# Paged decode attention: wider gathers, all rotary keys by gather, and gathers issued when their buffer is free

## Chip, cores and metric

One NeuronCore of a Trainium2 chip runs the whole program. The metric is the device time of one launch in microseconds (us), lower is better. Engines are named as in the profile: PE (matrix multiply), PEld (its weight loads), DVE (vector), ACT (scalar), POOL (GpSimd), SP (the sync engine, which here only issues DMAs).

## The reference, cut to what matters

One inference step of a one-layer decoder. It has a prompt part (1024 tokens) and a sample part: 8 sequences with 8 new tokens each and 4096 past tokens whose keys lie in a paged cache. The part that the change touches is the latent attention of the sample part:

```python
def one_seq(args):                       # one of the 8 sequences; 32 pages of 128 keys
    pt, ql, qr, cn, kn = args
    ckv = jnp.concatenate([cache_ckv[layer, pt].reshape(past, KV_LORA), cn], axis=0)   # 4096 x 256
    kr = jnp.concatenate([cache_kr[layer, pt].reshape(past, ROPE_DIM), kn], axis=0)    # 4096 x 32
    return _latent_attention(ql[None], qr[None], ckv[None], kr[None], q_pos, k_pos)[0]
# _latent_attention: scores = q_lat.ckv + q_rope.kr, masked softmax over the keys, then p.ckv
```

`pt` is a row of `page_table`, so the 32 MB of latents (`cache_ckv`) and 4 MB of rotary keys (`cache_kr`) that are read lie at pages known only at run time. All is float32.

## The kernel before, in words

The program is a row of blocks, and all engines meet between two blocks. The blocks of interest are `cross_prompt` (347 to 422 us of the trace, cross-attention of the prompt, during which the first decode keys are fetched), `decode_attention` (422 to 638 us), and `cross_decode` and `merge` behind it.

`decode_attention` works on 64 *groups* of 512 keys (four pages), eight to a sequence. A group of latents lies in a buffer as 128 partitions with four neighbouring keys in each (4 KB a partition). A *step* takes four groups; a sequence has an even step (n = 0, 8, 16, ...) and an odd step (n = 4, 12, ...). In a step:

- PE computes the scores of the step's four groups (line 1572: 64 matmuls in 128 passes with the 32-row tiles; line 1582: the rotary part; lines 1588 and 1589: the new tokens, in odd steps alone). An even step scores in two halves, with transposes between (lines 1547, 1556, 1598).
- PE then transposes the probabilities of groups that are two steps old (line 1598) and multiplies them with their latents (`values`, line 1614). The even step's value work is two *pairs* of groups with a transpose between; that of the odd step is also two pairs. `pv_done` counts the groups whose latents are no longer needed.
- DVE turns keys two groups at a time with 32x32 transposes (line 1068 latents, line 1077 rotary keys; `keys_done` counts pairs) and moves scores out of PSUM (line 1743, `keep_scores`). ACT takes exponentials and copies the transposed probabilities (line 1678).
- POOL issues one indirect DMA for each group of latents (line 1093, `gather_pages`): 128 row numbers, 4 KB from each row. There are 19 buffers; 19 gathers are issued in `cross_prompt`, 45 here. Before a gather POOL waits until the scores of its step are done, or five eighths of them (`mostly_scored`, line 1575), and until the buffer is free (`pv_done`, line 1847). Behind each four latent gathers it issues two rotary gathers of 512 B a row (line 1112), which serve the even groups.
- SP loads the rotary keys of the odd groups: it reads four page numbers into registers and issues four DMAs of 16 KB for each group (line 1104, 128 in all). Behind them in SP's queue stand the query loads of each sequence (line 1084), memory keys for `cross_decode` (line 1414), and blocks of `x` for `merge` (line 1419), which go into latent buffers once these are used for the last time (`x_free`, line 1457).

Row numbers are made in `cross_prompt`: one DMA copies the page table to all partitions (line 1157), and four DVE instructions (line 1357) make 32 * page + row within the page.

## Time and profile before

| | us |
|---|---|
| median of the runs shown (3) | 1426.12 |
| lowest, highest | 1425.38, 1431.34 |
| span of the profiled execution | 1420.3 |

The profiled execution has no total of its own beside its span here; the runs shown are other executions of the same program. A time on a row of the trace is counted from the start of the span. PE is busy for 96% of the span (1366.0 us), DVE for 60%, ACT for 37%, POOL for 17%. "Busy" PE is not PE at its peak: the lengths of matmuls are modelled, so the same work can take a short or a long stretch, and the start times are what to compare.

### The profile page before, as it was taken

To read this page: it belongs to the slowest core of one execution; us is meant where nothing else is said; L and a number is where in the kernel's file an instruction comes from. 1 tells how busy PE (TensorE), PEld (TensorE's weight loads), DVE (VectorE), ACT (ScalarE), POOL (GpSimd) and SP (SyncE) were. 2 spreads that over 40 slices of the span, in tenths; PEclk is the share of its full clock that TensorE was granted. 3 is DMA by queue.
4 is the path that set the end of the run, shared out by engine and by line. 5 is a ranking of instruction groups with operands and counts; after the bars stand their busy time and mean duration, and the time that the engine had idled before them with its cause. 6 is when DMAs were issued, how large, how long until landed. Compare 5 with 4: busy or idle time off the path is not lost.

```text
span 1420.3 us, 27840 instructions
## 1 busy us (share of the span) xinstructions
PE 1366.0 (96%) x11072; PEld 1198.0 (84%) x11072; DVE 851.7 (60%) x1672; ACT 519.4 (37%) x1105; POOL 247.6 (17%) x193
## 2 busy tenths in 40 slices
PE   7999989999988999998999999999999999999997
PEld 7999977766756565566999999999999999999885
DVE  3385358887676556546575857744444455568655
ACT  4221457666361322236333234434333342123100
POOL 3110037775542444401000000000000000000000
PEclk9999999999999999999999999999999999999999
DMA  6643020001372647668122131133333327452722
GB/s 237 201 151 104 1 89 1 1 1 40 127 262 65 199 150 232 217 253 316 46 55 82 45 91 46 45 99 101 110 98 101 119 91 267 159 200 75 267 89 75
DMA packets 108437, 174.36 MB, mean 123 GB/s; under 512 B 14002, under 2 KB 77298, under 8 KB 107028
## 3 DMA queue, kind: packets, MB, share of 16 engines
q1 hardware_dynamic: 98068, 136.92, 29.5%
q0 software_dynamic: 10240, 35.66, 7.7%
q8 instruction: 88, 1.44, 0.4%
q14 instruction: 41, 0.34, 0.1%
HBM read 138.49 MB, written 34.06 MB: 121 GB/s over the span
## 4 chain that ended last, share of the span: by engine, by line
PE 53%; DVE 0%; issue 0%; ACT 0%; DVEq 0%
PE ps L2501 36%; PE ps L2532 10%; PE ps L2566 6%; PE ps L2552 0%; DVE p_h L2874 0%; DVE p_h L2877 0%; DVE p_stats L2861 0%; DVE p_h L2857 0%; PE ps L2542 0%; DVE p_mv L2868 0%; ACT p_rt L2649 0%; DVE p_rs L2872 0%; DVE p_stats L2866 0%; DVE p_stats L2865 0%; DVE p_ve L2870 0%
## 5 line engine op out<-in xcount | busy, mean ns | idle before, releaser
L2501 PE MATMUL ps<-p_x,p_w 128*128 128x272 f32 x4032 | 506.7, 289 | 1.1 <-PEq L2032 0.7
L2501 PEld LDWEIGHTS ps<-p_x,p_w 128*128 128x128 f32 x4032 | 506.4, 188 | 1.4 <-issue 1.4
L2532 PE MATMUL ps<-p_uh,p_w 128*128 128x352 f32 (+1 forms) x576 | 141.9, 327 | 0.0
L1023 POOL TENSOR_SCALAR p_pr<-p_pr,p_rec 128x896 f32<-128x896 f32 (+3 forms) x64 | 112.6, 1769 | 133.0 <-DVE p_rec L987 132.7
L2751 DVE TENSOR_TENSOR p_w<-p_sum,p_w 128x512 fp32r<-128x512 f32 x94 | 65.0, 691 | 117.7 <-ACT p_w L1959 117.6
L1959 ACT ACTIVATE p_w<-p_wr 128x512 fp32r<-128x512 f32 x96 | 60.1, 627 | 131.4 <-PE ps L2532 76.0
L1572 PE MATMUL ps<-p_kT,p_q_rows 32*64 32x256 f32 x2048 | 90.7, 416 | 13.8 <-issue 9.2
L2532 PEld LDWEIGHTS ps<-p_uh,p_w 128*128 128x128 f32 x576 | 101.8, 188 | 0.0
L2532 PE MATMUL ps<-p_ul,p_w 128*128 128x352 f32 (+1 forms) x288 | 94.3, 328 | 0.0
L1572 PEld LDWEIGHTS ps<-p_kT,p_q_rows 32*64 32x64 f32 x2048 | 60.0, 144 | 40.7 <-issue 34.0
L2751 DVE TENSOR_TENSOR p_w<-p_wr,p_w 128x512 fp32r<-128x512 f32 x95 | 65.6, 690 | 38.0 <-ACT p_w L1959 37.4
L1068 DVE STREAM_TRANSPOSE p_kT<-p_rawc 128x1024 f32<-128x1024 f32 x64 | 77.0, 1228 | 12.3 <-DMA p_rawc<-cache_ckv,p_rows 11.6
L1093 POOL DMA_INDIRECT p_rawc<-cache_ckv,p_rows x64 | 65.2, 1018 | 108.6 <-issue 37.4
L1743 DVE CUSTOM_DVE_ANT_0 p_sc<-ps,p_zero 128x256 f32<-128x256 f32 x64 | 23.3, 421 | 72.5 <-PE ps L1582 42.8
L1959 ACT ACTIVATE p_w<-p_sum 128x512 fp32r<-128x512 f32 x96 | 59.8, 623 | 17.8 <-PE ps L2501 11.9
L1614 PE MATMUL ps<-p_rawc,p_pt 128*64 128x256 f32 x512 | 62.7, 385 | 2.9 <-ACT p_pt L1678 2.7
L1614 PEld LDWEIGHTS ps<-p_rawc,p_pt 128*64 128x64 f32 x512 | 34.7, 136 | 25.2 <-issue 5.0
L1678 ACT ACTIVATE p_pt<-ps 128x512 f32<-128x512 f32 x28 | 16.7, 597 | 103.0 <-DMA p_wr<-w_in 56.5
L2532 PEld LDWEIGHTS ps<-p_ul,p_w 128*128 128x128 f32 x288 | 54.1, 188 | 0.0
L933 ACT ACTIVATE p_pr<-ps,p_nmax 128x896 f32<-128x896 f32 (+3 forms) x64 | 47.4, 741 | 15.1 <-DVE p_nmax L981 14.3
L981 DVE TENSOR_REDUCE p_nmax<-ps 128x1 f32<-128x896 f32 (+3 forms) x64 | 48.5, 758 | 2.2
L2585 ACT ACTIVATE p_slots<-p_slots 128x544 f32<-128x544 f32 x36 | 23.8, 661 | 70.5 <-PE ps L2501 70.5
(340 smaller groups left out, 2459.8 us busy)
## 6 DMA issues: line engine op xcount, KB each, us to landing
p_wr<-w_in SPq DMA_DIRECT2D x48, 512.0 KB, 3.6
g_kept<-p_slots SPq DMA_DIRECT2D x48, 272.0 KB, 2.5
p_ring<-g_kept SPq DMA_DIRECT2D x16, 544.0 KB, 5.1
p_x<-x_kept SPq DMA_DIRECT2D x6, 1088.0 KB, 8.1
t_kept<-p_t_raw SPq DMA_DIRECT2D x16, 272.0 KB, 2.4
p_x<-t_kept SPq DMA_DIRECT2D x4, 1088.0 KB, 9.3
p_gy<-g_kept SPq DMA_DIRECT2D x8, 544.0 KB, 6.2
p_xs<-x_prompt SPq DMA_DIRECT2D x8, 512.0 KB, 4.2
```

The costliest lines, as they stand in the source:

```text
L933: nc.scalar.activation(pr[:, n % PR, 0:w], src[:, 0:w], ACT.Exp, bias=nmax[:, n % PR:n % PR + 1], accum_out=tot[:, n % PR:n % PR + 1]).the ...
L981: dve.tensor_reduce(nmax[:, n % PR:n % PR + 1], src[:, 0:w], AX, ALU.max, negate=True).then_inc(maxed, 1)
L1023: nc.gpsimd.tensor_scalar(pr[:, n % PR, 0:w], pr[:, n % PR, 0:w], rec[:, n % PR:n % PR + 1], None, ALU.mult).then_inc(normed, 1)
L1068: return dve.transpose(e["kT"][:, key_slot(n)].rearrange("p a d w -> p (a d w)"), e["raw_c"][:, s].rearrange("p a c -> p (a c)"))
L1093: nc.gpsimd.indirect_dma_start(e["raw_c"][:, n % NAT, :, :].rearrange("p a c -> p (a c)"), None, rows_in, bass.IndirectOffsetOnAxis(e["row ...
L1572: last = pe.matmul(cols(i, f), q_rows[rows, b % 2, d, :], kT[rows, x:x + S, 2 * f:2 * f + 2, d, :], start=(d == 0), stop=False, tile_posit ...
L1614: last = pe.matmul(ps[e * R:(e + 1) * R, to, 0:KVL], held[:, n % 2, f, e * R:(e + 1) * R], raw_c[:, n % NAT, 2 * e + f, :], start=(g == 0 ...
L1959: nc.scalar.activation(e["w"][:, q % NW, 0], w_source(e, q), ACT.Copy).then_inc(e["w_hi"], 1)
L2501: last = pe.matmul(ps[:, lo + z, 0:PW], w[:, q % NW, part, t, :], v[:, t, z * PW:(z + 1) * PW], start=(i in STARTS and t == 0 and n == 0), ...
L2532: last = pe.matmul(ps[:, BANK_OF[g % 8], 0:tn], w[:, q % NW, part, t, :], v[:, t0:t0 + tn], start=(t == 0 and z == 0), stop=(t == KH - 1 a ...
L2566: last = pe.matmul(ps[0:r, 2 * (i % 2) + half, :], v, o[t][:, half * BANK:(half + 1) * BANK], start=(t == 0 and q == 0), stop=(t == KT - 1 ...
L2751: dve.tensor_tensor(w[:, q % NW, 1], w_source(e, q), f32(w[:, q % NW, 0]), ALU.subtract).then_inc(w_lo, 1)
```

## The change

Latents and rotary keys are gathered with eight neighbouring keys a row, so that one gather brings 1024 keys (a *half*, h = 0 to 31: two groups, 8 KB a partition of latents, 1 KB of rotary keys). There are 10 buffers of halves for the latents (20 groups, before 19) and 4 for the rotary keys. All rotary keys come by gather; SP's 128 loads go. POOL no longer waits for scores: it waits for `pv_done` of the half that used the buffer (both groups), issues the latent gather, waits for `keys_done` of the rotary buffer, and issues the rotary gather, one h after the other. Row numbers come from eight small DMAs of the page table (element by element, 16 partitions each) and one DVE instruction. In every step from the third on, DVE turns the first of two key pairs ahead of `keep_scores` (before: in odd steps only). The buffers are rotated by two, and the order in which `x` blocks are loaded early is changed to fit.

```diff
-S, LAG, AHEAD, NAT, NSC, RAWR, IN_FLIGHT = 4, G, 6, G + 11, G + 4, 8, 4
+S, LAG, AHEAD, NSC, IN_FLIGHT = 4, G, 6, G + 4, 4
+ROWK, NH, NAT, RAWR = 8, NG // 2, 10, 4
+RPP = PAGE // ROWK
...
+def raw_slot(h):
+    return (h + NAT - 2) % NAT
...
-def gather_pages(nc, a, e, n):
-    x = n - IN_FLIGHT
+def gather_pages(nc, a, e, h):
+    x = h - IN_FLIGHT
     if x >= 0:
-        nc.gpsimd.wait_ge(e["raw_in"][x % NAT], 16 * (x // NAT + 1))
-    rows_in = a["cache_ckv"].rearrange("o n (p a) c -> (o n p) (a c)", a=4)
+        nc.gpsimd.wait_ge(e["raw_in"][raw_slot(x)], 16 * (x // NAT + 1))
+    rows_in = a["cache_ckv"].rearrange("o n (p a) c -> (o n p) (a c)", a=ROWK)
...
-def load_rotary(sp, a, e, regs, n):          # four DMAs of 16 KB from registers: removed
...
# cross_prompt, SP
-            sp.dma_start(e["pages"][:, :], a["page_table"].rearrange("(o b) n -> o (b n)", o=1)
-                         .broadcast_to((P, DECB * NPAGES))).then_inc(pages_in, 16)
+            for j in range(ROWK):
+                src = a["page_table"].rearrange("b (q j) -> j (b q)", j=ROWK)[j:j + 1, :].broadcast_to([RPP, NH])
+                sp.dma_start(e["rows"][RPP * j:RPP * (j + 1), :], src, allow_slow_non_contiguous=True).then_inc(pages_in, 16)
...
# cross_prompt, DVE
-            dve.wait_ge(pages_in, 32)
-            for j in range(4):  # four tensor_scalar on 32 partitions each
+            dve.wait_ge(pages_in, 16 * (ROWK + 1))
+            dve.tensor_scalar(e["rows"][:, :], e["rows"][:, :], float(RPP), e["row_in"][:, :], ALU.mult, ALU.add
+                              ).then_inc(rows_done, 1)
...
-X_EARLY = [(B11, 0), (B11, 1), (T1, 1), (T2, 1), (B21, 0)]
+X_EARLY = [(T2, 1), (B21, 0), (B11, 0), (B11, 1), (T1, 1)]
...
# decode_attention, DVE
-                early_keys = keys_at(n)[:1] if n % G == S and n > S else []
+                early_keys = keys_at(n)[:1] if n > S else []
...
# decode_attention, POOL
-            for n in range(-S, NG, S):
-                for x in range(n + G, n + G + S):
-                    if NAT <= x < NG:
-                        pool.wait_ge(mostly_scored if n % G else scored, n // S + 1)
-                        pool.wait_ge(pv_done, x - NAT + 1)
-                        gather_pages(nc, a, e, x)
-                for x in range(n + AHEAD + S, n + AHEAD + 2 * S, 2):
-                    if RAWR <= x < NG:
-                        pool.wait_ge(keys_done, (x - RAWR) // 2 + 1)
-                        gather_rotary(nc, a, e, x)
+            def fetch(h):
+                if NAT <= h < NH:
+                    pool.wait_ge(pv_done, 2 * (h - NAT) + 2)
+                    gather_pages(nc, a, e, h)
+                if RAWR <= h < NH:
+                    pool.wait_ge(keys_done, h - RAWR + 1)
+                    gather_rotary(nc, a, e, h)
+            fetch(RAWR)
+            for h in range(RAWR + 1, NH):
+                fetch(h)
```

## Rows read from the trace of the kernel before

**Rows 1.** Page, first line: span and instructions.
```profile
span 1420.3 us, 27840 instructions
```

**Rows 2.** Timeline of PE (start, length, engine, line, operation, count, idle before), last undisturbed sequence.
```profile
602.62 2.41 PE L1572 MATMUL ps<-p_kT,p_q_rows 32*64 32x256 f32 x64
...
614.26 3.71 PE L1572 MATMUL ps<-p_kT,p_q_rows 32*64 32x256 f32 x128
...
618.96 0.74 PE L1598 MATMUL ps<-ident,p_sc 128*128 128x128 f32 x4
...
623.24 0.24 PE L1547 MATMUL ps<-ident,p_sn 64*64 64x64 f32 x1
```

**Rows 3.** Timeline of PE, sequences in the middle of the stage.
```profile
464.84 3.84 PE L1572 MATMUL ps<-p_kT,p_q_rows 32*64 32x256 f32 x64
...
493.25 2.55 PE L1572 MATMUL ps<-p_kT,p_q_rows 32*64 32x256 f32 x40
...
497.05 0.24 PE L1547 MATMUL ps<-ident,p_sn 64*64 64x64 f32 x1
...
506.35 1.70 PE L1572 MATMUL ps<-p_kT,p_q_rows 32*64 32x256 f32 x28
...
515.91 0.75 PE L1598 MATMUL ps<-ident,p_sc 128*128 128x128 f32 x4
...
521.36 3.86 PE L1572 MATMUL ps<-p_kT,p_q_rows 32*64 32x256 f32 x64
```

**Rows 4.** Timeline of PE's weight loads where PE stands still in the scores.
```profile
508.87 0.13 PEld L1572 LDWEIGHTS ps<-p_kT,p_q_rows 32*64 32x64 f32 x1 [1.27 <-issue]
...
510.29 3.96 PEld L1572 LDWEIGHTS ps<-p_kT,p_q_rows 32*64 32x64 f32 x96 [0.59 <-issue]
...
524.09 0.67 PEld L1572 LDWEIGHTS ps<-p_kT,p_q_rows 32*64 32x64 f32 x23 [0.54 <-issue]
...
593.15 2.49 PEld L1572 LDWEIGHTS ps<-p_kT,p_q_rows 32*64 32x64 f32 x96 [0.60 <-issue]
```

**Rows 5.** Timeline of POOL: the last gather of three bursts.
```profile
508.34 1.03 POOL L1112 DMA_INDIRECT p_rawr<-cache_kr,p_rows  x1 [0.30 <-issue]
...
522.49 1.03 POOL L1112 DMA_INDIRECT p_rawr<-cache_kr,p_rows  x1 [0.30 <-issue]
...
602.42 1.03 POOL L1112 DMA_INDIRECT p_rawr<-cache_kr,p_rows  x1 [0.30 <-issue]
```

**Rows 6.** Windows (us, busy and count of each engine, PEclk, DMA share, GB/s).
```profile
511.00:512.00 1.00, 1.00 (x32) 1.00 (x24) 0.90 (x2) 0.00 (x0) 0.00 (x0) 0.50 0.24 72
...
615.00:618.00 3.00, 3.00 (x124) 2.60 (x112) 0.00 (x0) 0.00 (x0) 0.00 (x0) 1.00 0.95 398
```

**Rows 7.** One line's instructions: POOL's gathers of latents and of rotary keys (ns).
```profile
L1093 POOL DMA_INDIRECT p_rawc<-cache_ckv,p_rows x64: 1008/1014/1107, 380.1 to 601.1; - x64
...
L1112 POOL DMA_INDIRECT p_rawr<-cache_kr,p_rows x32: 1015/1026/1242, 370.7 to 602.4; - x32
```

**Rows 8.** Timeline of ACT and DVE: what waited around the odd and even scores.
```profile
518.84 0.60 ACT L1678 ACTIVATE p_pt<-ps 128x512 f32<-128x512 f32 x1 [12.68 <-DMA p_wr<-w_in]
...
528.94 0.42 DVE L1743 CUSTOM_DVE_ANT_0 p_sc<-ps,p_zero 128x256 f32<-128x256 f32 x1 [4.97 <-PE ps L1582]
```

**Rows 9.** One line's DMAs: `conv_w`, 512 single elements each; issue in ns, landing in us.
```profile
L2055 SPq DMA_DIRECT2D p_cw<-conv_w x3: 456/2550/3122, 642.5 to 645.6; - x3
...
DMA to landing us min/median/max: 6.9/7.2/7.2
```

**Rows 10.** Timeline of DVE in the block before the decode: row numbers and next work.
```profile
363.49 4.62 DVE L1357 TENSOR_SCALAR p_rows<-p_pages,p_row_in 32x64 int32<-32x64 int32 x4
375.56 1.29 DVE L1362 COPY p_qlat<-ps 128x512 f32<-128x512 f32 x2 [7.45 <-PE ps L1218]
```

**Rows 11.** Page, part 3: the DMA queue of instructions (packets, MB, share).
```profile
q8 instruction: 88, 1.44, 0.4%
```

**Rows 12.** Timeline of ACT: first use of an early loaded `x` block.
```profile
648.91 2.02 ACT L1427 ACTIVATE p_x<-p_x 128x2176 fp32r<-128x2176 f32 x1
```

More of the change, by code:

```diff
@@ L1061, in key_slot @@
     return (n + S) % (2 * S)
+def raw_slot(h):
+    return (h + NAT - 2) % NAT
 def turn_key_group(dve, e, n):
[L1066 to L1067 removed]
+    h, part = n // 2, slice(n % 2 * 4, n % 2 * 4 + 4)
+    dve.wait_ge(e["raw_in"][raw_slot(h)], 16 * (h // NAT + 1))
     return dve.transpose(e["kT"][:, key_slot(n)].rearrange("p a d w -> p (a d w)"),
[L1069 removed]
+                         e["raw_c"][:, raw_slot(h), part].rearrange("p a c -> p (a c)"))
 def turn_rotary(dve, e, n):
[L1074 to L1078 removed]
+    h = n // 2
+    dve.wait_ge(e["raw_r_in"][h % RAWR], 16 * (h // RAWR + 1))
+    x = key_slot(n)
+    return dve.transpose(e["rT"][:, x:x + 2].rearrange("p x a w -> p (x a w)"), e["raw_r"][:, h % RAWR, :])
 def load_queries(sp, k, e, b):
@@ L1168, in _ @@
                                  qlat[32 * z:32 * (z + 1), t, :, :]).then_inc(q_stored, 16)
-            for n in range(1, RAWR, 2):
-                load_rotary(sp, a, e, regs, n)
             sp.wait_ge(q_stored, 16 * 4 * CT)
@@ L1353, in _ @@
                 dve.tensor_copy(mkv[:, 0, j, :], ps[:, KV_BANK[0][j], :]).then_inc(kv_kept, 1)
-            dve.wait_ge(pages_in, 32)
-            for j in range(4):
-                part = slice(32 * j, 32 * (j + 1))
-                last = dve.tensor_scalar(e["rows"][part, :], e["pages"][part, :].rearrange("p (n z) -> p n z", z=4)[:, :, j],
-                                         32.0, e["row_in"][part, :], ALU.mult, ALU.add)
-            last.then_inc(rows_done, 1)
+            dve.wait_ge(pages_in, 16 * (ROWK + 1))
+            dve.tensor_scalar(e["rows"][:, :], e["rows"][:, :], float(RPP), e["row_in"][:, :], ALU.mult, ALU.add
+                              ).then_inc(rows_done, 1)
             dve.wait_ge(lat_done, 1)
@@ L1459, in x_free @@
         lo = x_at + X_AT[blk, part] * X_BLOCK
-        assert e["raw_r_end"] <= lo and lo + X_BLOCK <= e["end"] + 16 * NAT * KVL
+        size = 4 * ROWK * KVL
+        assert e["raw_r_end"] <= lo and lo + X_BLOCK <= e["end"] + NAT * size
         lo -= e["end"]
-        slots = range(max(lo, 0) // (16 * KVL), (lo + X_BLOCK - 1) // (16 * KVL) + 1)
-        return max(max(n for n in range(NG) if n % NAT == s) for s in slots) + 1
+        slots = range(max(lo, 0) // size, (lo + X_BLOCK - 1) // size + 1)
+        return 2 * max(max(h for h in range(NH) if raw_slot(h) == s) for s in slots) + 2
     late["x_free"] = x_free
@@ L1517, in _ @@
         def _(sp):
-            regs = [sp.alloc_register(f"page{j}") for j in range(4)]
-            for n in range(RAWR + 1, NG, 2):
-                sp.wait_ge(keys_done, (n - RAWR) // 2 + 1)
-                load_rotary(sp, a, e, regs, n)
-                b = n // G
-                if n % G == 3 and b >= 2:
-                    sp.wait_ge(scored, (b - 1) * G // S)
-                    load_queries(sp, k, e, b)
-                b, late_by = divmod(n - (NG - G - 3), 6)
-                if 0 <= b < KV_EARLY and not late_by:
-                    load_mem(sp, a, late["kv"][:, b], b, k["kv_early"][b])
+            for b in range(2, DECB):
+                sp.wait_ge(scored, (b - 1) * G // S)
+                load_queries(sp, k, e, b)
+                if b >= DECB - KV_EARLY:
+                    x = b - (DECB - KV_EARLY)
+                    sp.wait_ge(keys_done, NH - 9 + 3 * x)
+                    load_mem(sp, a, late["kv"][:, x], x, k["kv_early"][x])
             mid = list(range(KV_EARLY, KV_EARLY + KV_MID))
             for blk, part in X_EARLY:
-                if mid and late["x_free"](blk, part) > NG - LAG:
+                if mid and late["x_free"](blk, part) >= NG - LAG:
                     sp.wait_ge(scored, NG // S)
@@ L1597, in turn_probs @@
                 for w in range(4):
-                    last = pe.transpose(ps[:, probs_at(p)[0], w * P:(w + 1) * P], sc[:, (p + w // 2) % NSC, w % 2:HK:2],
+                    last = pe.transpose(ps[:, probs_at(p)[0], w * P:(w + 1) * P],
+                                        sc[:, (p + w // 2) % NSC, w % 2:HK:2],
                                         k["ident"][:, :])
```

55 lines of the change are left out of this document (18 added, 37 removed).

## The prediction

> **What bounds the kernel now.** The page comes first: span 1420.3 us [rows 1], and PE busy nearly all of it. Then the timeline of PE over the decode, because equal work must take equal time there. The last sequence whose scores meet almost no gather starts its even step at 602.62, its odd step at 614.26, and ends at 623.24: 20.62 us [rows 2]. The five sequences before start at 464.84 and so on up to 602.62: 137.78 / 5 = 27.56 us each [rows 2, 3]. The excess is 6.94 us a sequence, 34.7 us in five. One of them in parts [rows 2, 3]: first half of the even scores 493.25 to 497.05, 3.80 against 2.41, +1.4; the rest of the even step 9.30 against 9.23, nothing; odd scores 506.35 to 515.91, 9.56 against 4.70, +4.9; odd values 515.91 to 521.36, 5.45 against 4.28, +1.2.
>
> Nothing in the program holds PE in those scores: its weight loads stop for 0.5 to 1.3 us at a time and the releaser is "issue", no semaphore [rows 4]. So I looked at what else runs then. In POOL's timeline the last gather of the burst ends at 509.37 and PE takes up speed at 510.29, 0.92 later; in the next even step 523.52 and 524.09, 0.57 later [rows 4, 5]. The stretches of the other sequences have the same pair. Where POOL issues just one gather near the start of scores (602.42) the half costs 2.41 us in place of 3.8 [rows 2, 5]. Where the DMA engines are 95% busy with SP's large loads and POOL does nothing, PE runs 128 passes in 3.71 us [rows 2, 6]. I read this as: while POOL works on indirect DMAs, PE receives instructions slowly; values (few instructions for their time) hide it, scores (the densest stretch) don't. I have not shown this, only lined it up.
>
> Two followers. After the odd stall the granted clock is 0.50 of full speed, the 1.2 GHz level [rows 6]; PE had been idle in the stall, and the same 96 weight loads take 3.96 us; at full clock 2.49 [rows 4]: 1.5 us, seen in three of the five sequences. And with POOL busy during the odd step's tail, ACT starts on PE's transposes of 515.91 to 516.66 only at 518.84, though it had no other work [rows 3, 8]; PE's second pair of values waits for that. This is the +1.2.
>
> **The change part by part.** The sum is made against the span of 1420.3; the median of the runs shown is 5.8 above it, and I add the difference to the median.
>
> *Number of gathers.* A gather costs POOL 1.01 us with 4 KB rows and 1.03 with 512 B rows [rows 7], so by these rows its length hangs on the 128 rows and not on the bytes, and I take 1.01 for 8 KB too. With the 0.30 between two [rows 5] it is 1.32. A step now has 2 latent and 2 rotary gathers, a chain of 4 x 1.32 - 0.30 = 5.0 us, where it had 4 and 2 (7.6 us).
>
> *When they start.* Before, the even burst starts when the scores are done. Now the first gather of a step waits for the first pair of values, the second for the second pair. A pair takes 1.9 us and the transpose between 0.7, so in an even step the first pair ends 2.5 us ahead of the odd scores. The chain runs from -2.4 to +2.6 us of the odd scores; before, it ended at 509.37 - 506.35 = +3.0. Gain 0.4 a sequence. In the first odd step concerned (453.64) only three gathers ran, so there it loses about 1.3. Sum over six: -1.
>
> *Even scores.* The odd step's first pair ends 1.8 ahead of the even scores. The chain then ends at -1.7 + 5.0 = +3.3; before, 523.52 - 521.36 = +2.2. Stall longer by 1.1, less the tenth of the speed at which PE goes on: 1.0, times 5 steps: +5. This is the price of "as soon as the buffer is free", because free means late in the step, just ahead of the dense scores.
>
> *Odd tail.* No gather runs any more in the last part of the odd scores and the first pair. The late ACT start goes, 1.2 x 5 = -6. Of the scores behind the last stalled pass there is 510.29 + 3.96 = 514.25 to 515.91, 1.66, against 617.97 to 618.96, 0.99, in the clean sequence [rows 2 to 4]; I take 0.5 of that 0.67, x 5 = -2.5. What is late next there is PE itself.
>
> *Clock.* Three losses of 1.5. The odd stall shrinks, the even one grows; I take half back, -2, with bounds -4.4 (all) and +7.5 (also in five even steps).
>
> *SP's 128 small loads go.* SP issues them beside the stalls. I find no row in which they alone slow PE, so 0; the bound on the good side is the odd stall going at the even stall's smaller price, (4.9 - 1.4 - 1.5) x 5 = -10.
>
> *DVE's early keys in even steps* need 2.8 us (two transposes and a rotary one) of the 4.97 it idles ahead of `keep_scores` [rows 8]: hidden. If PE lost its stalls altogether, 1.4 of cover would go and the rest (0.8) still holds. The data are issued a step earlier than before relative to their use, so DVE's waits on gathers go, which PE didn't feel.
>
> *Twenty groups in place of nineteen and 4 x 1 MB in flight* touch the block before: same bytes, same order. 0.
>
> *Page table.* Eight DMAs of 512 single elements each stand in SP's queue behind a 2 MB load. The nearest rows are those of `conv_w`, 512 single elements too: 0.46 to 3.12 us to issue, 7.2 to land [rows 9]. From 348.7, the last lands between 348.7 + 8 x 0.46 + 7.2 = 360 and 348.7 + 8 x 3.12 + 7.2 = 381. The `conv_w` rows are from a stretch of full DMA engines; here they are idle after 359, so I take 370. DVE then makes row numbers, before 4.62 us from 363.49 and next needed at 375.56 [rows 10]. With 370 it is hidden; behind the waiting DVE stand the copies at 375.56, and behind them PE and the whole block, so with 381 it costs 6 to 9 us.
>
> *Order of x loads.* The last of the first group is issued at about 632, behind 3 MB of memory keys and two blocks issued since 623: 6.4 MB at 0.4 MB/us, landed by 641. Its use is at 648.91 [rows 12]: hidden, by 8 us.
>
> Sum: -1 + 5 - 6 - 2.5 - 2 = -6.5, about -7: span 1413.5, median 1419.
>
> **A rule weighed.** The instruction queue moved 88 packets, 1.44 MB [rows 11], 16 KB each. The Trainium skill, "DMA: Bandwidth & Descriptors", Queues, rings and completion order, says that a DMA engine takes turns between its rings packet by packet, and "Runtime: NRT & Kernel Launch", Instruction fetch mechanics, that instructions stream in by such blocks. If PE's stall were a block waiting behind gather packets, rows of 8 KB would make it wait longer, against the change. The row against it is the clean 128 passes under 95% load of SP's queue [rows 2, 6].
>
> **Rivals.**
> 1. *Longer stalls (slower).* The price of a gather goes by bytes or descriptors after all, or an instruction block waits behind the larger packets. For: PE is slow just while gathers run. Against: 4 KB and 512 B rows cost POOL the same [rows 7]. Place: the scores of 11 steps; price: with latent gathers of 2.03 us each chain of a step ends 2.0 later, 11 x 2.0 = +22, net +15: 1441. It decides from about 1.6 us a latent gather on (11 x 1.2 = 13, net +6). Waiting behind packets would give the same sign: all 34.7 us up by half, +17, less the 8.5 of the odd tail: 1435.
> 2. *Page table late.* Forecast -7 plus 6 to 9, and the gathers of the first halves start late too, for which I add up to 5: 1425 to 1434.
> 3. *Moved, not won.* The odd tail's 8.5 us don't come back, because another wait ends there, or even stalls drop the clock: between -1 and +2: 1426.
> 4. *Larger gain.* SP's small loads, or the odd burst of latents, were what made odd stalls long: -10 more, 1409 down to 1400 if most of the 34.7 us goes. For: an odd stall lets fewer passes through than an even one. Against: the same slow passes show where only rotary gathers run.
>
> **How the numbers follow.** A change of 0.5% is 7.1 us, about what a measurement of this kernel can tell from none. Chances: forecast 0.34 (1413 to 1424), longer stalls 0.18, page table 0.08, moved 0.18, larger gain 0.22. The forecast sits on the edge, so half of it counts as faster (0.17) and half as same (0.17). Faster: 0.17 + 0.22 + 0.02 of the moved case = 0.41. Same: 0.17 + 0.15 + 0.06 of the page table = 0.38. Slower: 0.18 + 0.02 of the page table + 0.01 of the moved case = 0.21. The range leaves out the last of the larger gain and of the longer stalls: 1401 to 1436.
>
> **What would show it.** Right: POOL's gathers still 1.0 us; even first halves at 4.5 to 5 us from 3.8, odd scores at 8 to 9.5, odd values at 4.3; sequences 26 to 26.5 us apart; row numbers made before 375. Wrong: a gather much over 1 us; stalls in scores that don't end within 1 us of POOL's last gather (then POOL isn't the cause); sequences at 21 to 23 us; or the first scores of the cross-attention later than 380.

## The result, and the profile after

| | before | after |
|---|---|---|
| median of 20 runs each, us | 1426.01 | 1429.55 |
| lowest, highest, us | 1422.99, 1431.34 | 1427.11, 1435.54 |
| span of the profiled execution, us | 1420.3 | 1426.3 |
| after / before | | 1.0031, 95% interval 1.0020 to 1.0042 |

The profiled execution of the changed kernel took 1428.10 us in all. The change made the kernel slower by 0.3%: the ratio is formed from all runs (the two medians alone give 1.0025), and its interval leaves out 1. The forecast was 7 us faster; the time is inside the range of 1401 to 1436, in the "same" band of 0.5%, and on the other side of no change. The spans of the two profiled executions are 6.0 us apart, the medians 3.5; the account below is of the 6.0.

The page of the changed kernel, first line and one group of part 5 (busy and mean ns of one, then the idle time before it and what ended most of it), and behind them the same group on the page of the kernel before:

```profile
span 1426.3 us, 27306 instructions
...
L1557 PEld LDWEIGHTS ps<-p_kT,p_q_rows 32*64 32x64 f32 x2048 | 58.8, 146 | 52.8 <-issue 46.8
```

```profile
L1572 PEld LDWEIGHTS ps<-p_kT,p_q_rows 32*64 32x64 f32 x2048 | 60.0, 144 | 40.7 <-issue 34.0
```

L1557 is the dense part of the scores (L1572 before). Its weight loads stand still for 46.8 us in all with the releaser "issue", 34.0 before: most of it is the stall that the prediction is about.

PE's timeline of one sequence and of the start of the next (start, length, engine, line, operation, count, idle before):

```profile
490.82 4.70 PE L1557 MATMUL ps<-p_kT,p_q_rows 32*64 32x256 f32 x60
495.86 0.66 PE L1557 MATMUL ps<-p_kT,p_q_rows 32*64 32x256 f32 x4 [0.34 <-issue]
496.45 0.24 PE L1532 MATMUL ps<-ident,p_sn 64*64 64x64 f32 x1
...
505.75 3.43 PE L1557 MATMUL ps<-p_kT,p_q_rows 32*64 32x256 f32 x52
509.96 2.25 PE L1557 MATMUL ps<-p_kT,p_q_rows 32*64 32x256 f32 x70 [0.77 <-issue]
...
513.42 0.75 PE L1581 MATMUL ps<-ident,p_sc 128*128 128x128 f32 x4
...
517.70 4.70 PE L1557 MATMUL ps<-p_kT,p_q_rows 32*64 32x256 f32 x60
...
523.81 0.31 PE L1532 MATMUL ps<-ident,p_sn 64*64 64x64 f32 x1
...
525.95 3.56 PE L1557 MATMUL ps<-p_kT,p_q_rows 32*64 32x256 f32 x64
```

They answer to [rows 2, 3]. The even first half takes 496.45 - 490.82 = 5.63 us (3.80 before), the odd scores 513.42 - 505.75 = 7.67 (9.56), the odd values 517.70 - 513.42 = 4.28 (5.45). Two rows at the end show the clock: the 64 passes of the second half take 3.56 us at 525.95, where they took 1.98 in the sequence before.

The same stretch of the weight loads, and POOL's timeline beside it; they answer to [rows 4, 5]:

```profile
490.82 1.08 PEld L1557 LDWEIGHTS ps<-p_kT,p_q_rows 32*64 32x64 f32 x43 [0.39 <-issue]
492.14 0.21 PEld L1557 LDWEIGHTS ps<-p_kT,p_q_rows 32*64 32x64 f32 x4 [0.25 <-issue]
...
494.42 0.21 PEld L1557 LDWEIGHTS ps<-p_kT,p_q_rows 32*64 32x64 f32 x5 [0.56 <-issue]
495.85 0.22 PEld L1557 LDWEIGHTS ps<-p_kT,p_q_rows 32*64 32x64 f32 x4 [1.22 <-issue]
```

```profile
490.08 1.02 POOL L1099 DMA_INDIRECT p_rawc<-cache_ckv,p_rows  x1 [7.79 <-PE ps L1598]
491.40 1.01 POOL L1107 DMA_INDIRECT p_rawr<-cache_kr,p_rows  x1 [0.30 <-issue]
492.72 1.02 POOL L1099 DMA_INDIRECT p_rawc<-cache_ckv,p_rows  x1 [0.30 <-issue]
494.04 1.02 POOL L1107 DMA_INDIRECT p_rawr<-cache_kr,p_rows  x1 [0.30 <-issue]
```

PE loads 43 weights at once, then three to five at a time, 0.75 us apart (the last gap is twice that), and does the last four 0.79 us after the last gather (494.04 + 1.02 = 495.06). POOL's chain starts 0.74 us ahead of the scores and ends 4.24 into them.

The granted clock after such a stall (windows of 1 us: time, busy and count of PE, PEld, DVE, ACT, POOL, then PEclk, DMA share, GB/s), which answers to [rows 6]:

```profile
490.00:491.00 1.00, 1.00 (x18) 0.47 (x21) 1.00 (x2) 0.06 (x1) 0.92 (x1) 1.00 0.00 0
523.00:524.00 1.00, 1.00 (x5) 0.17 (x3) 0.00 (x0) 0.00 (x0) 0.00 (x0) 0.50 1.02 401
...
528.00:529.00 1.00, 1.00 (x26) 0.56 (x18) 0.00 (x0) 0.00 (x0) 0.00 (x0) 0.50 0.00 0
```

From 523 to 529 us the clock stands at 0.50, the 1.2 GHz level, behind the stall of the even scores. Before, it fell behind the odd stall. In the changed kernel it falls in the even steps of 517.70, 547.49 and 579.08 and in one odd step (565.45).

Where the time went, from PE's start times in the two timelines (five sequences, 464.84 to 602.62 before, 463.87 to 608.95 after, us in five):

| part of a sequence | before | after | difference |
|---|---|---|---|
| even scores, first half | 18.97 | 29.20 | +10.2 |
| rest of the even step | 46.49 | 54.42 | +7.9 |
| odd scores | 46.09 | 40.05 | -6.0 |
| odd values | 26.23 | 21.41 | -4.8 |
| sum | 137.78 | 145.08 | +7.3 |

The changed kernel is 0.97 us ahead where the five begin, and wins 0.44 in the sequence behind them: 7.3 - 0.97 - 0.44 = 5.9 of the 6.0 us between the two spans. So nothing is lost behind the decode. The lead of 0.97 us comes from ahead of it: the first scores start at 421.42, before at 422.99.

### The profile page after: what moved, and what is told of

It reads as the page before. It is cut to its first block, busy times and chain, and to the rows that moved or that the text cites. A ratio compares the mean times of both kernels' runs of the same rounds, so it can differ in the third digit from the quotient of the medians.

```text
span 1426.3 us, 27306 instructions
## 1 busy us (share of the span) xinstructions
PE 1374.4 (96%) x11072; PEld 1198.5 (84%) x11072; DVE 846.8 (59%) x1669; ACT 519.0 (36%) x1105; POOL 215.0 (15%) x161
## 3 DMA queue, kind: packets, MB, share of 16 engines
q0 software_dynamic: 6144, 37.75, 7.1%
## 4 chain that ended last, share of the span: by engine, by line
PE 52%; DVE 0%; issue 0%; ACT 0%; DVEq 0%
PE ps L2486 36%; PE ps L2517 10%; PE ps L2551 6%; PE ps L2537 0%; DVE p_h L2859 0%; DVE p_h L2862 0%; DVE p_stats L2846 0%; DVE p_h L2842 0%; PE ps L2527 0%; DVE p_mv L2853 0%; ACT p_rt L2634 0%; DVE p_rs L2857 0%; DVE p_stats L2851 0%; DVE p_stats L2850 0%; DVE p_ve L2855 0%
## 5 line engine op out<-in xcount | busy, mean ns | idle before, releaser
L1557 PE MATMUL ps<-p_kT,p_q_rows 32*64 32x256 f32 x2048 | 101.5, 425 | 15.1 <-issue 8.8
L1557 PEld LDWEIGHTS ps<-p_kT,p_q_rows 32*64 32x64 f32 x2048 | 58.8, 146 | 52.8 <-issue 46.8
L1727 DVE CUSTOM_DVE_ANT_0 p_sc<-ps,p_zero 128x256 f32<-128x256 f32 x64 | 23.3, 421 | 82.6 <-PE ps L1565 51.1
L1099 POOL DMA_INDIRECT p_rawc<-cache_ckv,p_rows x32 | 32.7, 1021 | 131.2 <-PE ps L1598 105.9
```

The source lines that it names most:

```text
L1099: nc.gpsimd.indirect_dma_start(e["raw_c"][:, raw_slot(h), :, :].rearrange("p a c -> p (a c)"), None, rows_in, bass.IndirectOffsetOnAxis(e[ ...
L1557: last = pe.matmul(cols(i, f), q_rows[rows, b % 2, d, :], kT[rows, x:x + S, 2 * f:2 * f + 2, d, :], start=(d == 0), stop=False, tile_posit ...
```

## The experiments

Theory A is the reading of the prediction: while POOL works on indirect DMAs, PE gets its instructions slowly, and only the dense scores feel it. The rivals were the traffic of the gathered rows (B), a slowing of every kind of work (C), and, for single steps, those named with each run. Each ratio is to the kernel before, run beside it on the same chip, with its 95% interval.

### Gathers after the scores

```diff
 # decode_attention, POOL (lat and rot: the two halves of fetch)
-            fetch(RAWR)
-            for h in range(RAWR + 1, NH):
-                fetch(h)
+            for h in range(4, 10):
+                rot(h)
+            for n in range(2 * S, NG, S):
+                pool.wait_ge(scored, n // S + 1)
+                for h in (n // 2 + 4, n // 2 + 5):
+                    lat(h)
+                for h in (n // 2 + 6, n // 2 + 7):
+                    rot(h)
```

> The changed kernel with one thing moved: POOL waits until the scores of step n are done, then issues the step's two latent and two rotary gathers one after the other. The chain of four still lasts about 5.0 us, the bytes are the same, and the time from the end of the scores to the next scores is about 5 us. Theory A (PE gets its instructions slowly while POOL works on indirect DMAs; scores feel it, values don't): the stalls leave the scores but for a rest of under 1 us at their start. Even first halves fall from 5.6 to 6.1 us to 2.4 to 3.2, odd scores from 7.7 to 4.7 to 5.5, the granted clock stays at 1.00, the sequences are 20.5 to 23 us apart (29.0 now), and 30 to 40 us of the 44 us that five sequences lose against the clean one come back: span 1386 to 1397. Theory B (it is the traffic of the gathered rows that holds PE up; 2.3 MB a step take some 6 us at 400 GB/s and so reach 1 to 2 us into the next scores, and lie in them as they did): stalls in the scores stay at over half their size, sequences of 26 us or more, span above 1410. Theory C (POOL's gathers slow PE in every kind of work, and only the scores show it as stalls): the step keeps its length, the values grow by what the scores lose: span 1420 to 1430.

Measured: 1396.70 us against 1424.30, ratio 0.9789 [0.9760, 0.9818]; span 1397.6, 28.7 below the changed kernel. PE's timeline:

```profile
483.47 2.08 PE L1557 MATMUL ps<-p_kT,p_q_rows 32*64 32x256 f32 x31
...
487.10 0.24 PE L1532 MATMUL ps<-ident,p_sn 64*64 64x64 f32 x1
...
496.43 4.15 PE L1557 MATMUL ps<-p_kT,p_q_rows 32*64 32x256 f32 x127
...
501.79 0.74 PE L1581 MATMUL ps<-ident,p_sc 128*128 128x128 f32 x4
```

The sequences are 22.4 to 23.0 us apart (29.0 in the mean of the changed kernel) and the odd scores take 5.36, as A said; the span is 0.6 above A's 1386 to 1397. The even first half, 3.63, is longer than A's 3.2 and still the largest loss: POOL's chain of this step starts at 480.16 and ends at 485.15, 1.7 us into the scores. The same bytes and the same gathers, moved by 2.6 and 3.1 us against the two scores (the chain now starts 3.3 ahead of the even ones, where it was 0.74), change the time by 2.4%. C falls. B misses its figures (sequences of 26 us or more), but as the traffic moved together with the gathers, it takes the next runs to part the two.

### The same gathers with an eighth of the bytes

```diff
 # gather_pages for h >= NAT
-    rows_in = a["cache_ckv"].rearrange("o n (p a) c -> (o n p) (a c)", a=ROWK)
+    rows_in = a["cache_kr"].rearrange("o n (p a) c -> (o n p) (a c)", a=ROWK)
```

> The changed kernel, where the latent gathers of the decode stage (halves 10 to 31) fetch 1 KB rows of the rotary cache in place of 8 KB of latents: the same instructions on POOL, with an eighth of the bytes. It leaves out the latents of those halves. Theory A (POOL's work on the indirect DMA is what slows PE): each gather stays at 1.0 us, even first halves stay at 5.6 to 6.1 us, odd scores at 7.7, sequences at 28 to 30 us, span within 3 us of 1426. Theory B (traffic): with 2 x 128 KB in place of 2 x 1 MB a step the stalls go; even first halves under 3 us, sequences under 23 us, span under 1400.

Measured: span 1425.7 against 1426.3. A window of the stretch before the first clock loss shows the traffic, 84 GB/s here and 211 in the changed kernel; PE's and POOL's timelines of this run show the half and the gathers as long as before:

```profile
490.00:495.00 5.00, 4.27 (x62) 1.91 (x59) 3.91 (x5) 2.77 (x11) 3.66 (x4) 1.00 0.29 84
```

```profile
490.31 4.27 PE L1568 MATMUL ps<-p_kT,p_q_rows 32*64 32x256 f32 x58
...
495.98 0.24 PE L1543 MATMUL ps<-ident,p_sn 64*64 64x64 f32 x1
```

```profile
489.57 1.02 POOL L1110 DMA_INDIRECT p_rawc<-cache_kr,p_rows  x1 [7.78 <-PE ps L1609]
...
493.54 1.03 POOL L1118 DMA_INDIRECT p_rawr<-cache_kr,p_rows  x1 [0.31 <-issue]
```

The five sequences take 145.08 us, the changed kernel's number to the last digit. The bytes of the gathered rows don't hold PE up in the dense scores, nor does the number of packets: the queue of the gathers moved 4032 packets and 17.57 MB over this run, 6144 and 37.75 MB in the changed kernel. An instruction block that waited behind gather packets would have waited less here, and PE didn't. So the mechanism that the prediction built on two sections of the Trainium skill ("Runtime: NRT & Kernel Launch", Instruction fetch mechanics, and "DMA: Bandwidth & Descriptors", Queues, rings and completion order) isn't what stalls the dense scores; whether the rules themselves hold, this run doesn't test.

### The same bytes without gathers, from SP and from POOL

```diff
 # decode_attention, SP (halves 10 to 31; POOL issues none of them)
+                sp.wait_ge(pv_done, 2 * (h - NAT) + 2)
+                sp.dma_start(raw_c[h], c_rows[P * h:P * (h + 1)]).then_inc(sp_in[raw_slot(h)], 16)
+                sp.wait_ge(keys_done, h - RAWR + 1)
+                sp.dma_start(raw_r[h], r_rows[P * h:P * (h + 1)]).then_inc(sp_r_in[h % RAWR], 16)
```

> The changed kernel, where halves 10 to 31 are no longer gathered by POOL: SP issues one plain DMA for each half of latents (1 MB) and one for its rotary keys, when the same buffers are free, from 128 consecutive rows (so the page table isn't followed there, the only work left out). The traffic is the same in bytes, row length and time; POOL has no gathers after about 475 us. Theory A (POOL's work on indirect DMAs slows PE): the stalls go from the sequence that starts near 464 us on; even first halves 2.4 to 2.8 us, odd scores 4.7 to 5.2, clock 1.00, sequences 20.2 to 22 us, span 1380 to 1395. Theory B (traffic): even first halves over 5 us, sequences of 28 us or more, span above 1420.

Measured: 1384.04 us in one run, span 1382.2. PE's timeline, a whole sequence:

```profile
523.01 1.98 PE L1577 MATMUL ps<-p_kT,p_q_rows 32*64 32x256 f32 x64
524.92 0.24 PE L1552 MATMUL ps<-ident,p_sn 64*64 64x64 f32 x1
...
534.22 3.71 PE L1577 MATMUL ps<-p_kT,p_q_rows 32*64 32x256 f32 x128
...
538.92 0.74 PE L1601 MATMUL ps<-ident,p_sc 128*128 128x128 f32 x4
...
543.20 1.98 PE L1577 MATMUL ps<-p_kT,p_q_rows 32*64 32x256 f32 x64
```

543.20 - 523.01 = 20.19 us, even first half 1.91, odd scores 4.70: the stalls are gone from the dense scores under the full traffic (414 GB/s from 534 to 538 us). Three earlier sequences take 20.7 to 21.5, because PE's weight loads stop for 0.3 to 1.1 us in the rotary passes of the even step's second half, with no gather on POOL; that is another loss, and stays open below. The same with POOL as the issuer:

```diff
 # gather_pages and gather_rotary for h >= NAT
-    nc.gpsimd.indirect_dma_start(..., rows_in, bass.IndirectOffsetOnAxis(e["rows"][:, h:h + 1], 0), ...)
+    nc.gpsimd.dma_start(..., rows_in[P * h:P * (h + 1)])
```

> The changed kernel, where POOL issues halves 10 to 31 at the same points as plain DMAs of 128 consecutive rows and not as indirect ones (it leaves out following the page table there). It tells what it is on POOL that slows PE. If it is the making of descriptors from row numbers alone: stalls go, as with SP's plain DMAs (span near 1382, sequences 20.2 us). If it is any DMA that POOL's software issues: stalls stay, in proportion to how long POOL works on each (with the same 1.0 us a DMA: sequences of 27 us and more, span above 1410).

Measured: 1384.63 us in one run, span 1382.8, sequences of 20.2 and 20.9 us. POOL is busy 0.53 us for each plain DMA, at the same points:

```profile
500.15 0.53 POOL L1109 DMA_DIRECT2D p_rawc<-cache_ckv  x1 [6.16 <-PE ps L1614]
```

```profile
501.39 1.98 PE L1573 MATMUL ps<-p_kT,p_q_rows 32*64 32x256 f32 x64
503.30 0.24 PE L1548 MATMUL ps<-ident,p_sn 64*64 64x64 f32 x1
```

So it isn't any DMA from POOL's queue; it is the indirect ones. POOL works half as long on a plain one, but 1.1 us of this work lies beneath the first half that starts at 501.39 and costs nothing, where in the kernel before 0.8 us of an indirect one beneath the half of 602.62 goes with 2.34 us in place of 1.91 [rows 2, 5]. And POOL busy with arithmetic in their place does nothing either:

```diff
 # decode_attention, POOL, halves loaded by SP as above
+                pool.wait_ge(pv_done, 2 * (h - NAT) + 2)
+                for _ in range(7):
+                    nc.gpsimd.tensor_scalar(dummy[:, :], dummy[:, :], 1.0, None, ALU.mult)
```

> The kernel in which SP loads halves 10 to 31 (the page table isn't followed there), while POOL, at the points where the changed kernel issues its gathers, does seven small multiplications for each half, 2 to 3 us and so about 5 us a step, beneath the scores. If it is the gathers' own work that slows PE: sequences of 20.2 to 20.6 us, span 1382 to 1384. If POOL being busy with anything slows PE: even first halves of 4 us or more, sequences over 25 us, span over 1405.

Measured: 1381.65 us in one run, span 1379.8; POOL works 2.13 us at 499.81 and again at 502.09, and the even first half that starts at 501.37 takes 1.91. The sequences are 20.2 to 21.5 us apart, some longer than expected, again by rotary passes and not by the dense scores.

### When free, but with the old rows

```diff
 # the kernel before, POOL
                     if NAT <= x < NG:
-                        pool.wait_ge(mostly_scored if n % G else scored, n // S + 1)
                         pool.wait_ge(pv_done, x - NAT + 1)
```

> The kernel before (4 KB rows, 19 buffers, SP's small loads) with one thing done: the latent gathers no longer wait for scores, only for their buffer. Theory A (the place of the chain against the scores decides, and the change lost by its place what it won by its width): the chain of 6 gathers (7.6 us) starts inside the values as in the changed kernel and lies almost wholly on scores that last 2.4 and 4.7 us without it; 5 us or more of a chain lie beneath scores in each step, against 3.0 and 2.2 before: slower than before by 10 to 35 us, 1436 to 1460. Rival (the order of the issue does not matter, the size of the rows did it): within 5 us of before, 1420 to 1430.

Measured: 1474.22 us against 1422.84, ratio 1.0359 [1.0336, 1.0383], 51 us slower: the sign of A, and more than its upper end. The rival (order doesn't matter) falls. POOL's burst and PE's scores:

```profile
488.71 1.01 POOL L1093 DMA_INDIRECT p_rawc<-cache_ckv,p_rows  x1 [10.55 <-PE ps L1614]
...
495.35 1.01 POOL L1093 DMA_INDIRECT p_rawc<-cache_ckv,p_rows  x1 [0.30 <-issue]
```

```profile
491.14 1.52 PE L1572 MATMUL ps<-p_kT,p_q_rows 32*64 32x256 f32 x35
492.94 0.45 PE L1572 MATMUL ps<-p_kT,p_q_rows 32*64 32x256 f32 x2 [0.27 <-issue]
...
497.29 4.32 PE L1572 MATMUL ps<-p_kT,p_q_rows 32*64 32x256 f32 x83 [0.34 <-issue]
```

PE runs 35 passes, then one or two at a time, some 0.7 us apart, and takes up speed at 497.29, 0.93 us after the last gather. I had priced the time beneath the scores and not the clock: it is 0.965 over the whole run (0.991 before), and it falls behind each stalled even half. There the rest of the even step takes 10.9 to 12.3 us in place of 9.3, 12 us in the five such steps. The other 39, which still hold what the clock took in the odd scores, lie a little above A's upper end of 35.

With this, the change comes apart into its two parts, as ratios to the kernel before on the same chip:

| | gathers after the scores | gathers when the buffer is free |
|---|---|---|
| 4 KB rows | 1.000 (before) | 1.0359 |
| 8 KB rows | 0.9789 | 1.0031 (the change) |

Width (with all that was changed along with it) is worth -2.1% alone; freeing POOL from the scores costs 2.5% with wide rows (1.0031 / 0.9789) and 3.6% with narrow ones. The cells aren't pure: the kernel before waits for five eighths of the odd scores, the one below it for all of them.

### What POOL's 0.95 us are worth

The early rotary gathers (halves 4 to 7) were moved out of the first decode scores, first alone in the changed kernel, then with the gathers after the scores:

```diff
 # end of cross_prompt, POOL
+            for h in range(RAWR, 2 * RAWR):
+                pool.wait_ge(e["keys_done"], h - RAWR + 1)
+                gather_rotary(nc, a, e, h)
```

> The changed kernel with the rotary gathers of halves 4 to 7 issued at the end of the block before the decode (as their buffers come free) and not in the first steps of the decode. Under theory A (POOL's indirect DMAs slow PE's supply in scores) the first scores from 421 us on lose their stalls, in which up to four gathers of 1.3 us lie: 2 to 5 us earlier at the first even step of the third sequence, all later steps unchanged, span 1421 to 1424. If instead the start of the decode is bound by the turning of keys on DVE, nothing moves: span 1425 to 1428. If the block before waits for these gathers at its end, up to 2 us are lost.

Measured: ratio 1.0013 [0.9994, 1.0032]. The third sequence begins 1.8 us earlier, at 437.93 (A: 2 to 5), but not "all later steps unchanged": the clock fell in the even steps of all five sequences (for a shorter time in that of 489.05), where the changed kernel had three, and the span is 1425.9, 0.4 under the changed kernel. In this profiled execution the clock ate the gain. Over the ten executions the ratio is 0.2% under the changed kernel's 1.0031 [1.0020, 1.0042], but the intervals overlap, so whether the 1.8 us (0.13%) survive isn't decided.

> The kernel whose four gathers of a step wait for the end of the step's scores, with the early rotary gathers (halves 4 to 7) taken out of the first decode scores as well. Theory A (only gathers beneath scores cost anything): the start of the decode gives the 1.8 us that it gave alone (third sequence at 437.93 against 439.76), and no step that follows has a clock loss to eat it up, since no stall is left that is long enough: 1394 to 1396 us, span 1.5 to 2 us under 1397.6. Rival: the later start of the decode (423.6 against 421.4) and DVE's keys are what bound the first two sequences: no gain, 1397 to 1399.

Measured: 1396.65 us, ratio 0.9812 [0.9788, 0.9836], no better than without (0.9789 [0.9760, 0.9818]). The median lies just above my 1394 to 1396, and the intervals are too wide to tell 2 us. The trace shows what ran against the gain. The even first halves are shorter than in the run without the move (2.9 to 3.5 us against 3.5 to 3.9), but the weight loads of the rotary passes stop for 0.4 to 0.9 us in four even steps where that run has no stop, and in the last sequence's even step the clock falls behind such a stall:

```profile
576.21 0.60 PE L1568 MATMUL ps<-p_rT,p_qrope 32*64 32x256 f32 x5
578.63 0.68 PE L1568 MATMUL ps<-p_rT,p_qrope 32*64 32x256 f32 x11 [1.82 <-issue]
...
581.34 3.68 PE L1601 MATMUL ps<-p_rawc,p_pt 128*64 128x256 f32 x16
```

PE waits 1.82 us for nothing in the rotary passes, with no gather on POOL; then the clock falls, and the first values take 3.68 us in place of 1.95. The run without the move has the same stall at the same place (its weight loads stop for 1.89 us ahead of 581.50), but its clock stays at 1.00, and the rest of its step is 3.4 us shorter.

Then the release was made earlier, to meet POOL's lag:

```diff
 # scores, PE, and POOL's wait
                 if NB - 1 not in part:
                     return
+                last.then_inc(dense_done, 1)
...
-                pool.wait_ge(scored, n // S + 1)
+                pool.wait_ge(dense_done, n // S + 1)
```

> As the run beside it (gathers after the scores, early rotary gathers moved), but POOL is released by the last dense pass of the scores and not by the end of the rotary and new-token passes, 0.6 us earlier in even steps and 1.5 us earlier in odd ones. The chain of four ended 1.7 us into the even scores (485.15 against 483.47) and 0.3 into the odd ones (496.80 against 496.43). Theory A with the 0.95 us that POOL needed each time from its release to its gather: the chain now starts at the end of the odd scores, ends 0.2 us into the even scores and before the odd scores, and the even first half falls from 3.5 us to about 2.4, odd scores from 5.4 to 4.8 to 5.0: 1.3 to 1.8 us a sequence, 6 to 10 us in all: 1386 to 1390. Rival: the gather slows the rotary passes that it now lies beside, and half or all of it is lost again: 1391 to 1396.

Measured: 1389.79 us, ratio 0.9761 [0.9740, 0.9783], 6.9 us under the run beside it. PE's and POOL's timelines:

```profile
486.13 1.21 PE L1570 MATMUL ps<-p_rT,p_qrope 32*64 32x256 f32 x16
...
501.94 1.08 PE L1561 MATMUL ps<-p_kT,p_q_rows 32*64 32x256 f32 x23
...
504.82 0.24 PE L1536 MATMUL ps<-ident,p_sn 64*64 64x64 f32 x1
```

```profile
487.31 1.01 POOL L1099 DMA_INDIRECT p_rawc<-cache_ckv,p_rows  x1 [6.38 <-PE ps L1561]
...
501.60 1.03 POOL L1107 DMA_INDIRECT p_rawr<-cache_kr,p_rows  x1 [0.31 <-issue]
```

The chain ends at 502.63, 0.7 us into the even scores, which take 2.88 (3.4 in the run beside it); the odd scores take 4.70, the clean length. The time is at the upper end of A's 1386 to 1390, with a half of 2.9 in place of 2.4. The rival (1391 to 1396) falls: rotary passes at 486.13 do take 1.21 us in place of 0.64, but they are over (487.34) when the gather starts (487.31), and the kernel with SP's loads has such passes too (1.12 us at 507.30 of its trace). With the last kernel below it is the fastest here that does the whole work.

### The clock

```diff
 # scores, PE, in the kernel whose halves SP loads; POOL answers after six small multiplications
+                    if d == 1 and n % G == 0 and 3 <= n // G <= 6:
+                        last.then_inc(dummy_set, 1)
+                        pe.wait_ge(dummy_set, 7 * (n // G - 2) + 1)
```

> The kernel in which SP loads halves 10 to 31 (no gathers in the middle of the decode; the page table isn't followed there), with one pause of PE put into the first half of the even scores of four sequences: after 32 passes PE waits until POOL has done six small multiplications, some 2.5 to 3 us, about what the stall of the changed kernel takes there (even first half 5.6 to 6.1 us against 2.4). Theory A (the granted clock falls because PE stands still at this place, whatever holds it): in at least two of the four the clock reads 0.50 behind the pause, 64 passes then take 3.5 us in place of 1.98, and the four sequences are 24.5 to 26 us apart. Rival (the fall belongs to the gathers, or to a supply of instructions that trickles): the clock stays at 1.00 and the four sequences are 22.7 to 23.3 us apart, 20.2 and the pause.

Measured: 1401.51 us in one run (1384.04 without the pauses, on another chip). One of them in PE's timeline, and the clock behind it:

```profile
506.84 1.12 PE L1579 MATMUL ps<-p_kT,p_q_rows 32*64 32x256 f32 x32
509.98 1.94 PE L1579 MATMUL ps<-p_kT,p_q_rows 32*64 32x256 f32 x32 [2.02 <-POOL p_dummy L1859]
511.86 0.31 PE L1554 MATMUL ps<-ident,p_sn 64*64 64x64 f32 x1
```

```profile
507.00:508.00 1.00, 0.96 (x32) 0.43 (x27) 1.00 (x3) 1.00 (x4) 0.00 (x0) 1.00 0.84 352
...
511.00:512.00 1.00, 1.00 (x22) 0.22 (x8) 0.00 (x0) 0.00 (x0) 0.00 (x0) 0.50 1.00 339
```

A plain semaphore wait of 2.02 us, with no gather beside it, takes the clock from 1.00 to 0.50 in three of four cases: the 32 passes behind it take 1.94 to 2.02 us in place of 1.12. In the fourth, with a wait of 2.05 us, they take 1.12. The four sequences are 22.5, 24.0, 24.0 and 25.5 us long, so shorter than A's 24.5 to 26, since the fall was missing once and shorter than I had taken it; together 96.0, against 82.6 for the same four without pauses. That PE stands still is enough for a fall of the clock; the gathers aren't needed.

### DVE's early keys

```diff
-                early_keys = keys_at(n)[:1] if n > S else []
+                early_keys = keys_at(n)[:1] if n % G == S and n > S else []
```

> The changed kernel with DVE's order of before in even steps: both key pairs are turned behind the scores' move, not one ahead of it. My prediction costed this edit at nothing. If that is so: 1427 to 1431, as the changed kernel. Rival: the keys of the odd scores come late without it (DVE has 4 x 0.42 us of moves and two pairs of 2.8 us to do inside a step whose values last 5.7 us): PE waits for DVE ahead of the odd scores, 1 to 3 us in each of seven sequences, 1435 to 1450.

Measured: 1421.92 us against 1423.31, ratio 0.9997 [0.9979, 1.0016]. That was lower than both had it, and as large as the whole loss of the change, so it was run again beside the changed kernel:

> The changed kernel itself, once more, as the yardstick for the two runs beside it on the same chip. Its ratio to before was 1.0031 [1.002, 1.0042]: 1.002 to 1.005 here.

> The changed kernel with DVE's order of before in even steps, beside the changed kernel on one chip (alone on another it stood at 0.9997 [0.9979, 1.0016] to before, against 1.0031 for the change, though its even first halves and odd scores had the same lengths within 0.2 us and its profiled span was 1426.5 against 1426.3). Theory 1 (the order of DVE costs nothing, as I predicted; the difference was the clock, which falls after another set of stalls in each execution): within 0.2% of the yardstick, ratio to before 1.001 to 1.005. Theory 2 (the early keys in even steps cost 4 to 5 us by work of DVE that lies ahead of the scores' move): 0.3% under the yardstick, ratio 0.998 to 1.001.

Measured: 1.0043 [1.0024, 1.0061] for the changed kernel and 1.0049 [1.0029, 1.0069] with DVE's old order, spans 1429.2 and 1429.3. Theory 1 holds: no cost of the early keys is seen, and Theory 2's 0.998 to 1.001 lies outside the interval. The 0.3% on the other chip went with a higher mean clock (0.984 to 0.992 over those ten executions, most at 0.987 or more); why it was higher there isn't shown. In the 20 runs of the changed kernel the time goes with the mean clock: 1427.11 us at 0.988, 1427.8 to 1429.9 at 0.986, 1435.47 at 0.979.

> The fastest kernel so far (gathers released by the last dense pass of the scores, early rotary gathers moved) with DVE's order of before in even steps. Here no stall hides DVE, so the early key pair matters more, if it does. Theory 1 (costs nothing): ratio to before 0.975 to 0.978 as with it. Theory 2 (the early keys cost): 0.971 to 0.974. Rival (with the stalls gone DVE is what PE waits for, and the early pair is needed): PE waits for keys ahead of the odd scores, 0.980 or more.

Measured: 1389.24 us, ratio 0.9741 [0.9723, 0.9760] against 0.9761 [0.9740, 0.9783] with the early keys, on another chip; the intervals overlap. The rival (PE waits for keys) falls, and between theory 1 and 2 this run alone doesn't decide; the pair above does.

## Why the prediction was wrong

**What held.** The reading of the mechanism, and part of what was to show it: gathers still take 1.02 us with 8 KB rows, the stall ends 0.8 us after POOL's last gather, odd values take 4.28. The rest of that list missed: even first halves take 5.6 to 6.1 us (4.5 to 5 forecast), odd scores 7.7 in four of the five (8 to 9.5), and the sequences are 26.9 to 31.6 us apart (26 to 26.5). In the run with 1 KB rows a gather takes 1.02 us as well. The Trainium skill, "Perfetto Trace Analysis", DMA Instruction — SWDGE (GPSIMD), says that the row of such an instruction ends when the last descriptor is made, not when the data have moved; that the two lengths are the same agrees with it. The page table was in time: DVE makes the row numbers at 363.45, against the 370 that I had taken and the 375.56 from which it would have cost. Nothing was lost by the loads of x or behind the decode, and the pair of runs shows no cost of the early keys.

**What failed**, in the terms of the sum (us, from the two PE timelines; beside the five sequences they take in the odd step ahead of them, as the prediction's sum of six did):

| term | forecast | measured |
|---|---|---|
| *Even scores*, the stall at full clock | +5 | +9.3 |
| *Clock* | -2 | +5.6 |
| *Odd tail*, late ACT | -6 | -6.0 |
| *Odd tail*, the scores, with *When they start* | -3.5 | -1.0 |
| ahead of the decode, and the last sequence | 0 | -2.0 |
| sum | -6.5 | +5.9 |

1. *Even scores* is the first step that failed: the mechanism was right and the term was mis-sized. I let the chain start when the first pair of values ends (1.7 us ahead of the scores). POOL starts 0.95 us later than its release. The trace of before has this lag; I didn't read it. There the scores' last row and the gather that they release are these, PE's and POOL's timelines of the kernel before:

```profile
500.10 0.64 PE L1582 MATMUL ps<-p_rT,p_qrope 32*64 32x256 f32 x16
```

```profile
501.72 1.02 POOL L1093 DMA_INDIRECT p_rawc<-cache_ckv,p_rows  x1 [6.35 <-PE ps L1582]
```

500.10 + 0.64 = 500.74 to 501.72 is 0.98 us. With it the chain ends at -0.74 + 4.98 = +4.2 and not at +3.3, and the stalled half takes 5.64 us, not 4.8: 0.85 x 5 = 4.2 us. The kernel with the earlier release shows the value of the lag from the other side: 0.6 to 1.5 us earlier, 6.9 us faster.

2. *Clock* had the wrong sign, inside its bounds (-4.4 to +7.5), and is the larger miss of the two. Before, it cost 4.9 us, 1.6 in each of three odd scores. After, 10.5: 1.7 in one odd step, 7.9 in the rest of three even steps and 0.9 in two of their first halves. I had noted that the even stall would grow, and took back half of the loss all the same, because no even stall had dropped the clock in the trace of before. But there the stalled half took 3.8 us; the change took it to 5.6 and more, which is longer than any even half of that trace. The run with pauses shows that standing still for 2.02 us inside 64 passes is enough. The shorter odd stall did what was forecast: its clock loss fell from 4.9 to 1.7.

3. *Odd tail*, the scores, and *When they start* gave 1.0 of 3.5 us, by the same unread lag. The chain was to run from -2.4 to +2.6 us of the odd scores; it runs from -1.56 to +3.42 (504.19 to 509.17 against 505.75), 0.4 later at its end than before and not 0.4 earlier. At full clock, four of the five odd scores are 0.3 us shorter; the fifth gives 1.8, and the first odd step with gathers loses as much (7.54 us against 5.73).

4. *Late ACT* came as forecast. Four of the five late starts lie in the five sequences (4.8 us), the fifth in the odd step just ahead of them, where ACT began at 462.31 before (5.47 us of odd values, now 4.28). The decode starts 1.57 us earlier, which the sum had at nothing; what gave that isn't shown.

The rival *moved, not won* (-1 to +2 on the span) named the mechanism that came, "even stalls drop the clock", but not the longer stall; the span's +6.0 lies beyond it. The rival *larger gain* fell with SP's 128 small loads gone and the stalls still there. *Longer stalls* had the right sign for another reason, and so by luck: the gathers aren't longer, they lie worse.

**What stays open.** Why POOL's work on an indirect DMA slows PE's instructions, and plain DMAs and arithmetic on POOL don't, isn't shown; nor is the slowness of some rotary passes with no gather beside them (weight loads stop for 0.2 to 2.3 us). So indirect DMAs aren't all that can hold up PE's instructions. In the even steps this pause always comes at one place of PE's program, which moves by one pass a sequence: behind 11 of the 16 rotary passes near 465 us, then behind 10, 9, 8, 7 and 6, in the kernels with SP's loads, with the moved rotary gathers and with the earlier release alike, where it shows. That is how a block of instructions that comes late would look, and the dense scores, which get a few passes at a time, look otherwise; no run tests it. The part of SP's 128 small loads in the 2.1% of width wasn't run by itself. Why one stall of a given length drops the clock and the next doesn't was not tried.

## What to carry to other kernels

When an engine starves for instructions beside another engine's indirect DMAs, place the gathers beneath the stretch with the longest instructions (here the values), and count the lag from release to start (here 0.95 us): "as soon as the buffer is free" can be the worst place. Make fewer, wider gathers, since one keeps POOL for the same 1.02 us with 1 KB and with 8 KB a row. And where a change lets one stall grow and another shrink, price the clock at each of them by itself: a stall that never dropped it may do so when it is 2 us longer.

## What the runs showed of the hardware

- An indirect DMA of 128 rows keeps POOL for 1.02 us with 512 B to 8 KB a row, a plain DMA for 0.53 us; beside the first, PE gets one to six weight loads about each 0.75 us in the dense scores, beside the second and beside POOL's arithmetic it runs them at full speed.
- PE does 23 to 43 weight loads of the dense scores before the first gap (43 in the even and 38 in the odd scores of the changed kernel, 23 to 36 in the five sequences of the kernel before).
- A wait of PE of 2.02 us amid dense work took the granted clock to 0.50 in three of four cases; four pauses cost 13.4 us, of which 4 x 2.02 = 8.1 is PE's idle time itself.
- Equal executions of the changed kernel differ by up to 8 us, and the time goes with the mean clock (0.988 to 0.979), so a single run of this kernel couldn't tell a loss of 3.5 us.
